# A two-layer encoder step on one core: when VectorE finishes the first output tile's norm, and where the lower parts of turned rows stand between the layers

## What was changed

On VectorE `layer_norm` is cut in two: `statistics(t)` keeps the row statistics, and `layer_norm(t)` the rest. Tile 0's statistics stay in step 3; its centring and scaling are taken from there and put into step 4, behind `logits_out(0)` and ahead of `mixed_out(1)`. On ScalarE `root(0)` moves behind the copies of groups three and four of tile 2. The other tiles keep their order. This holds in both layers.

In the tail, `rows_lo_x` of the tile before is put behind `normalise(t)` instead of ahead of it for t = 2, 3 and 4, and ahead of `centre_2(1)` for t = 1. This only happens between layer 0 and layer 1.

```
@@ ScalarE, output stage
                     probs_out(t - 1, range(2))
-                    root(t - 3)
+                    if t > 3:
+                        root(t - 3)
                     probs_out(t - 1, range(2, 4))
+                    if t == 3:
+                        root(0)
                     mixed_hi(t - 2)
@@ VectorE, output stage
+                def statistics(t):
+                    row_stats(t).then_inc(var1_done, 1)
+                    dve.drain()
+
                 def layer_norm(t):
-                    row_stats(t).then_inc(var1_done, 1)
-                    dve.drain()
                     if t == 0:
...
                     if t >= 4:
                         logits_out(t - 4)
+                    if t == 4:
+                        layer_norm(0)
                     mixed_out(t - 3)
...
                     if t < NT + 1:
-                        layer_norm(t - 3)
+                        statistics(t - 3)
+                        if t > 3:
+                            layer_norm(t - 3)
                         attention_out(t - 1)
                         mixed_lo(t - 2)
@@ VectorE, tail
+                        if more and t == 1:
+                            rows_lo_x(l + 1, 0)
                         centre_2(t)
-                        if more and t:
+                        normalise(t)
+                        if more and t > 1:
                             rows_lo_x(l + 1, t - 1)
-                        normalise(t)
                     if more:
                         rows_lo_x(l + 1, NT - 1)
```

More of the change, by code:

```diff
@@ L1326, in spread, with layer_norm @@
                     return dve.scalar_tensor_tensor(out=xt, in0=xt, scalar=rs[:, t:t + 1], in1=shift, op0=ALU.mult, op1=ALU.add)
-                def layer_norm(t):
+                def statistics(t):
                     row_stats(t).then_inc(var1_done, 1)
                     dve.drain()
+                def layer_norm(t):
                     if t == 0:
```

## The program it belongs to

```
h = x @ w_in                         # columns: q 512, k 128, v 128, u 512, gv 512
A = window_attention(rope(q), rope(k), v, sinks)          # 8 heads, 2 kv heads, 64-row chunks
B = gelu(u) * (tril(W_s[g]) @ LN(gelu(gv)) + b[g])        # 4 groups, 128-row chunks
mixed = concat(RMSNorm(A), RMSNorm(B)) @ w_o
x = LN(alpha * x + mixed)                                 # first norm of the layer (ln1)
x = LN(alpha * x + moe(x))                                # second norm (ln2)
# moe: sigmoid router shared by the layers, 16 experts in 4 groups, the best group, then
# the two best experts in it; an expert is (silu(x @ wg) * (x @ wu)) @ wd with 512 inner columns
```

## Where the time went without the edit

| | |
|---|---|
| median of 3 runs | 1161.46 us (1160.75 to 1166.99) |
| profiled execution | 1164.74 us, span 1163.1 us |
| busy: TensorE products | 1043.3 us, 90% of the span |
| busy: VectorE | 894.6 us, 77% |
| busy: ScalarE | 718.1 us, 62% |
| busy: GpSimd | 188.7 us, 16% |
| mean granted TensorE clock | 0.950 of full speed |
| chain that ended last | TensorE 57%, transfers 17%, VectorE 10%, issue 6%, ScalarE 4% |

### Profiler output for the unedited kernel

How to read it: one execution, slowest core, us unless ns; L and a number is a source line. 1 busy time by engine, 2 the same in 40 slices (tenths; PEclk the granted TensorE clock), 3 DMA queues, 4 the chain that set the end, 5 groups by cost and what they waited for, 6 DMA issues and landing times.

```text
span 1163.1 us, 16849 instructions
## 1 busy us (share of the span) xinstructions
PE 1043.3 (90%) x5403; PEld 875.7 (75%) x5403; DVE 894.6 (77%) x1148; ACT 718.1 (62%) x887; POOL 188.7 (16%) x162
## 2 busy tenths in 40 slices
PE   5999999969989999999389999998799999999950
PEld 4988888857878888887278878887677888888840
DVE  2696674579978999887757858646897888888956
ACT  2424765356868888877524266734576888787852
POOL 3000000016421101110020000000372311221100
PEclk9999889979989999999799999899899999999985
DMA  9423120339999999997734222020799999999934
GB/s 316 160 80 110 40 78 19 110 103 318 366 344 379 387 385 384 385 375 303 222 103 145 81 83 92 27 101 27 248 303 381 376 381 392 379 379 378 374 120 163
DMA packets 117061, 273.27 MB, mean 235 GB/s; under 512 B 10304, under 2 KB 13344, under 8 KB 116992
## 3 DMA queue, kind: packets, MB, share of 16 engines
q1 hardware_dynamic: 101232, 236.80, 56.6%
q0 software_dynamic: 14464, 33.01, 8.1%
q10 hardware_dynamic: 1296, 2.62, 0.6%
HBM read 262.02 MB, written 25.22 MB: 247 GB/s over the span
## 4 chain that ended last, share of the span: by engine, by line
PE 57%; DMA 17%; DVE 10%; issue 6%; ACT 4%; DVEq 3%; POOL 3%; SPq 0%; ACTq 0%; POOLq 0%
DMA raw_far<-in_w_gate 9%; PE bankA L2093 9%; PE bankA L1801 8%; PE bankB L2093 7%; PE bankB L1801 7%; PE bankC L2116 5%; PE bankD L2116 5%; PE bankC L1801 3%; POOL slot_rows L727 3%; PE bankD L1801 3%; PE bankG L1881 3%; DVE w_lo L453 2%; PE bankE L1789 2%; PE bankF L1789 2%; ACT w_hi L447 2%
## 5 line engine op out<-in xcount | busy, mean ns | idle before, releaser
L453 DVE TENSOR_TENSOR w_lo<-raw,w_hi 128x2048 fp32r<-128x2048 f32 (+1 forms) x152 | 340.7, 2261 | 57.1 <-ACT w_hi L447 54.1
L447 ACT ACTIVATE w_hi<-raw 128x2048 fp32r<-128x2048 f32 (+1 forms) x152 | 287.1, 1893 | 120.9 <-PE bankC L1801 40.9
L453 DVE TENSOR_TENSOR w_lo<-raw_far,w_hi 128x2048 fp32r<-128x2048 f32 x64 | 146.4, 2288 | 14.5 <-ACT w_hi L447 14.5
L447 ACT ACTIVATE w_hi<-raw_far 128x2048 fp32r<-128x2048 f32 x64 | 122.8, 1919 | 46.8 <-PE bankB L2093 22.6
L2093 PE MATMUL bankA<-w_hi,xe_hi 128*128 128x512 f32 x256 | 100.7, 394 | 3.4 <-DVE xe_lo L468 3.2
L2093 PE MATMUL bankB<-w_hi,xe_hi 128*128 128x512 f32 x256 | 102.8, 402 | 0.6 <-DVE w_lo L453 0.6
L2093 PE MATMUL bankB<-w_hi,xe_lo 128*128 128x512 f32 x256 | 100.1, 391 | 0.0
L2093 PE MATMUL bankA<-w_hi,xe_lo 128*128 128x512 f32 x256 | 99.9, 390 | 0.0
L2093 PE MATMUL bankB<-w_lo,xe_hi 128*128 128x512 f32 x256 | 99.8, 390 | 0.0
L2093 PE MATMUL bankA<-w_lo,xe_hi 128*128 128x512 f32 x256 | 99.8, 390 | 0.0
L707 POOL DMA_INDIRECT y_rows<-expert_out,idx x32 | 47.9, 1495 | 189.0 <-ACT expert_out L1005 181.3
(11 more groups left out here) (430 smaller groups left out, 2459.5 us busy)
## 6 DMA issues: line engine op xcount, KB each, us to landing
raw<-in_w_up SPq DMA_DIRECT2D x64, 1024.0 KB, 11.3
raw_far<-in_w_gate SPq DMA_DIRECT2D x60, 1024.0 KB, 12.3
raw<-in_w_down SPq DMA_DIRECT2D x60, 1024.0 KB, 12.3
raw<-in_w_in SPq DMA_DIRECT2D x12, 1024.0 KB, 8.8
raw<-in_w_o SPq DMA_DIRECT2D x8, 1024.0 KB, 5.5
x_rows<-x POOLq DMA_DIRECT2D x10, 512.0 KB, 3.0
raw<-in_w_gate SPq DMA_DIRECT2D x4, 1024.0 KB, 8.2
raw_far<-in_w_down SPq DMA_DIRECT2D x4, 1024.0 KB, 12.3
```

The source lines that it names most:

```text
L447: act.activation(w_hi[:, s % RB, :, 0:n], raw_unit(s)[:, :, 0:n], ACT.Copy).then_inc(hi_done, 1)
L453: dve.tensor_tensor(w_lo[:, s % RB, :, 0:n], raw_unit(s)[:, :, 0:n], w_hi[:, s % RB, :, 0:n].bitcast(F32), ALU.subtract).then_inc(lo_done, 1)
```

## On the chip

Run time went down by 1.3%.

The changed kernel takes 1145.99 us in the median (1145.47 to 1152.04, 4 runs); beside it the kernel before took 1161.11. The ratio is 0.987, 95% interval 0.983 to 0.991. In two later batches it was 0.983 (0.979 to 0.987) and 0.986 (0.982 to 0.990); three batches together put the gain at some 17 us. One of the six runs of the first of these two batches took 1341.8 us at a granted clock of 0.74; the ratio leaves it out, and without it that batch's median is 1144.78 us. The forecast was 1146.4.

What follows compares the result with a forecast made beforehand. TensorE, mostly the chain around the changed places, was taken to stall on late ScalarE and VectorE work, then run at half clock. 5.1 + 5.2 + 4.8 = 15.1 us off the 1161.46 us median gave 1146.4 us, range 1140 to 1156.

Steps and rivals of the forecast that it cites:

- Part 1: Attention part, both layers: root(0) behind all four copies, tile 0's norm a step later; 5.1 us and 5.2 us less.
- tile 3's step: Attention part: tile 3, where the root is not late, as model for tile 2; third group to mixed rows 3.52 us.
- The norm's cover: VectorE's 3.18 us gap before TensorE's second output half: the moved norm's 2.65 us fit, some 0.5 are left.
- Part 2: Tail between the layers: lower parts behind a tile's norm, tile 0's pair ahead of `centre_2(1)`; 4.8 us less.
- B: Attention part: clock falls in tile 2's step without a stall; price some 3.6 us, time 1150; chance 0.12.
- C: Attention part: stall moves one tile on, to `root(1)` in tile 3; part 1 given back, 1156.7 us; chance 0.08.
- D: Tail: TensorE meets bank E instead, for as long; 1.2 of 4.8 us remain, time 1150; chance 0.10.
- E: Layer 1's expert rounds: 8 weight transfers on the chain each take 2.7 us longer, time 1168; chance 0.04.

Runs made afterwards that it cites:

- the first half alone: Kernel before, with only tile 0's pair of lower-part subtractions put ahead of `centre_2(1)` in the tail; 1160.49 us, ratio 1.000.
- the delayed norm: Changed kernel with four unneeded statistics, 2.47 us, on VectorE behind the moved norm; 1145.54 us, ratio 0.990 against the kernel before.

## Afterwards

### Why the prediction was right, and where it wasn't

**Part 1, the size.** 5.1 and 5.2 us were forecast, 5.13 and 5.28 came from third group to output product. The model behind the sum, tile 3's step, held in its pieces too: the last copy out of bank D was put 6.23 us behind the third group, and ended there (161.96 + 0.62 - 156.35 = 6.23); the output product was put 7.27 behind it, and came at 7.19 (the products in bank D and the hand-over, 1.01 in the sum with its estimate of 0.1, took 0.96). In 14 layers of seven profiled executions with part 1 it is 7.18 or 7.19; in the eight layers without any of it and without added products, 11.67 to 12.54.

**Part 1, what earns it.** Here the working was incomplete. It credited the whole gain to the root and treated the norm's move as a cost that is hidden. The root alone earned nothing: its wait was replaced by one of 2.40 us, for a bank that VectorE reads late because the norm stands in front. "Next late are the scores of tile 4, which take over bank D" is true only once the norm is out of the way; with the norm in place the next late thing is VectorE. The sum came out right because the change had both edits in it.

**The norm's cover.** Forecast 0.5 us left, measured 0.52. What lies beyond that edge was not lost in full: 2.47 us more, 1.95 beyond it, brought 1.49 us of idle time on TensorE and 1.70 us of time.

**Part 2.** The first projection starts 1.2 us earlier, the idle time ahead of tile 2's turn is 1.04 us (forecast: about 1), and tile 1's projection takes 5.49 instead of 6.72, in the changed kernel's chain of waits:

```profile
580.63 5.49 PE bankB L1812 x24
```

4.8 us were forecast, 4.84 are in the table; over seven profiles with part 2 the tail takes 36.5 us in the mean, over five without any of it 41.7, a difference of 5.2.

**What the sum lacked.** The gap at the loop's top. In eight profiled executions with the lower parts behind the norm it is 0.1 to 1.3 us (mean 0.5), in six without 1.5 to 2.2 (mean 1.8). So 1.3 us more belong to part 2, and to its second half, since the first half alone kept a gap of 2.24. The profile names no releaser. But the traces hold single transfers, and in all 14 executions the gap ends 1.55 to 1.67 us after the end of a 16 KB transfer on one of the queues that the profile marks as carrying instructions (615.40 and 617.01 in the kernel before, 602.37 and 603.95 in the changed one). So TensorE waits there for instructions, as far as fixed distances can show it. This transfer starts in every execution when the 1 MB of weights issued shortly before is nearly or just through: in the kernel before transfers fill the time until then (a share of 0.95 from 612 to 614), in the changed one they are over sooner (0.00 from 602 to 604). That the weights hold the instructions up is argued from these times only.

**Profile and median.** The stalls were taken off the median and not off the profiled time, which the batches bear out. The terms as measured, with the gap, make 2 x 5.2 + 5.2 + 1.3 = 16.9 us, and the three batches gave 15.2, 19.5 and 15.8 (ratio times median). That the forecast came within half a microsecond of the first median is luck: the interval of that batch alone allows 10 to 20 us, and the sum lacked the gap. What else parts the profiles varies in all of them, changed or not: the wait for the experts' rows is 13.7 to 15.8 us, and the stretch from the output product of layer 1's tile 3 to the end 381 to 386.

**The rivals.** B is false: the clock was 1.00 through the whole step of transposes and 64-column products. By the Trainium skill, "TensorE: Matmul & The Clock Gate", Part 4 on the PE-mode transpose, transposes don't count as a busy engine the same way as other products. Read as the prediction read it, the clock would have fallen in that step without any wait; the windows from 156 to 164 show 1.00 for this mix of transposes, 64-column products and scores, and the measurement decides. (The prediction's price of B is also mis-added: 0.7 + 2 + 1.2 is 3.9 and not 3.6.) C is false: the cover held. A late norm does stop TensorE, as the delayed norm shows, but at the turning of tile 1's rows and not behind `root(1)`; and that stall of 1.49 us didn't take the clock, so it cost 1.7 us per layer and not the whole of part 1. A longer delay was not tried. D is false: 1.04 us of idle time, not 3. E is false: the share of transfers on the chain of waits rose from 17% to 25%, and weight transfers stand there in layer 0 too, but with lengths like those of the earlier trace rows, as in this row of the changed kernel's chain:

```profile
394.17 13.34 DMA raw_far<-in_w_gate
```

The expert part didn't become longer: 383.90 to 383.55 us in layer 1.

### What to carry to other kernels

When two instructions of one late step stand on two engines, ask of each move by itself what is late next: here the root's move only pays with the norm's, and neither earns anything alone. A tile that runs the same lines without the stall was a good model of the step without it here, to a tenth of a microsecond. And count the clock behind a wait as part of the wait's price: here it was nearly half.

### What the runs showed of the hardware

One and the same wait of 1.3 us on TensorE, in the same place of the program, is followed by half the clock in some executions and by the full clock in others: 8 of 24 layers, 11.0 to 12.45 us against 7.81 for the same work, and both within one execution (layer 0 and layer 1 of the changed kernel). What decides it the traces don't show. It is worth 3.2 to 4.6 us in each layer where it happens, in a kernel whose runs behind the ratios lie 6.6 to 7.8 us apart within a batch.

Behind the other waits on the moved steps the outcome was the same each time: after 0.41, 1.04, 1.49 and 1.70 us the clock stayed at 1.00, after 2.40 to 3.08 us it went to 0.50. How long it stayed there differs: in the kernel with the root alone some 3 us in layer 0 and some 10 in layer 1.
